# Low-part weight subtractions of the mixer moved from VectorE to GpSimd

**Profile.** One profiled execution on the slowest core, in us unless ns is written; L12 is line 12 of the kernel. 1 busy time (PEld: TensorE's weight loads), 2 busy tenths in 40 slices (PEclk: granted clock), 3 DMA queues, 4 the chain that ended last, 5 costly groups with the idle time before them and its releaser, 6 DMA issues.

```text
span 660.5 us, 9389 instructions
## 1 busy us (share of the span) xinstructions
PE 644.4 (98%) x3210; PEld 525.9 (80%) x3210; DVE 384.2 (58%) x565; ACT 299.2 (45%) x485; POOL 69.0 (10%) x88
## 2 busy tenths in 40 slices
PE   7999999999999999999999999999999999999996
PEld 7887776867777677889888888888888888888885
DVE  3448548655844875985655555555555554463455
ACT  5548337525732853763533333333333433362351
POOL 4402102111210302411000000000000000000002
PEclk8999999999999999999999999999999999999999
DMA  9544223312422235562433333333333123521323
GB/s 279 179 128 121 72 65 92 100 46 81 127 64 64 95 114 174 180 167 68 128 94 97 95 95 95 95 95 95 95 95 95 33 81 101 164 68 53 101 69 127
DMA packets 87111, 69.15 MB, mean 105 GB/s; under 512 B 2266, under 2 KB 76170, under 8 KB 87091
## 3 DMA queue, kind: packets, MB, share of 16 engines
q1 hardware_dynamic: 85618, 63.62, 31.9%
q0 software_dynamic: 1472, 5.26, 2.6%
HBM read 66.76 MB, written 2.12 MB: 104 GB/s over the span
## 4 chain that ended last, share of the span: by engine, by line
PE 87%; ACT 4%; DVE 3%; issue 3%; POOL 1%; DMA 1%; DVEq 0%; SPq 0%; POOLq 0%; ACTq 0%
PE bank L434 79%; PE bank L515 2%; ACT work L830 2%; PE bank L579 1%; PE bank L445 1%; PE bank L504 1%; DMA gains<-in_norm_mix_pre_dram 1%; PE bank L567 1%; PE bank L505 1%; DVE work L1168 1%; DVE ws L1051 1%; POOL ws L360 1%; ACT work L885 0%; DVE work L1141 0%; PE bank L557 0%
## 5 line engine op out<-in xcount | busy, mean ns | idle before, releaser
L434 PE MATMUL bank<-hT,ws 128*128 128x512 f32 (+1 forms) x1872 | 412.4, 376 | 3.4 <-DVE work L1186 2.6
L434 PEld LDWEIGHTS bank<-hT,ws 128*128 128x128 f32 x1872 | 327.9, 188 | 64.1 <-issue 4.1
L434 PE MATMUL bank<-ws,yT 128*128 128x512 f32 x720 | 166.7, 390 | 0.3 <-PE bank L434 0.3
L434 PEld LDWEIGHTS bank<-ws,yT 128*128 128x128 f32 x720 | 134.3, 188 | 28.5 <-issue 1.1
L1051 DVE TENSOR_TENSOR ws<-raw,ws 128x1024 fp32r<-128x1024 f32 x85 | 103.4, 1218 | 5.7 <-ACT ws L771 5.2
L771 ACT ACTIVATE ws<-raw 128x1024 fp32r<-128x1024 f32 x88 | 92.4, 1052 | 17.7 <-PE bank L434 14.0
L1330 DVE TENSOR_TENSOR ws<-raw,ws 128x1024 fp32r<-128x1024 f32 x22 | 26.9, 1224 | 51.2 <-ACT ws L1011 51.2
L988 ACT ACTIVATE gains<-bank,conv 128x512 f32<-128x512 f32 x22 | 17.1, 779 | 75.0 <-PE bank L434 75.0
L1011 ACT ACTIVATE ws<-raw 128x1024 fp32r<-128x1024 f32 x22 | 23.3, 1057 | 56.2 <-PE bank L434 56.2
L988 ACT ACTIVATE rot<-bank,conv 128x512 f32<-128x512 f32 x22 | 17.1, 779 | 67.7 <-PE bank L434 67.7
L1307 DVE SCALAR_TENSOR_TENSOR gains<-bank,conv,gains 128x511 f32<-128x511 f32 x22 | 16.5, 750 | 52.8 <-ACT gains L988 52.8
(11 more groups left out here) (111 smaller groups left out, 492.3 us busy)
## 6 DMA issues: line engine op xcount, KB each, us to landing
raw<-in_w_up_dram SPq DMA_DIRECT2D x44, 512.0 KB, 3.8
raw<-in_w_in_dram SPq DMA_DIRECT2D x28, 512.0 KB, 4.1
raw<-in_w_down_dram SPq DMA_DIRECT2D x22, 512.0 KB, 3.8
raw<-in_w_out_dram SPq DMA_DIRECT2D x16, 512.0 KB, 3.5
xs<-in_x_dram SPq DMA_DIRECT2D x4, 512.0 KB, 6.4
work<-bias_vectors POOLq DMA_DIRECT2D x4, 512.0 KB, 4.0
work<-in_decay_dram POOLq DMA_DIRECT2D x4, 512.0 KB, 4.5
out_dram<-work SPq DMA_DIRECT2D x4, 256.0 KB, 2.1
```

The costliest lines, as they stand in the source:

```text
L434: return nc.tensor.matmul(dst, st, mv, start=start, stop=stop)
```

**Timings so far.**

| | before |
|---|---|
| time, median of 2 runs | 662.37 us (662.24 to 662.5) |
| profiled execution, its own time | 662.24 us |
| span of that execution in the trace | 660.5 us |
| mean granted TensorE clock | 0.996 of full |
| TensorE busy (PE) | 644.4 us, 98% |
| VectorE busy (DVE) | 384.2 us, 58% |
| ScalarE busy (ACT) | 299.2 us, 45% |
| GpSimd busy (POOL) | 69.0 us, 10% |

**Task.**

```python
h = rmsnorm(x, norm_mix_pre[l])
proj = jnp.einsum('bsd,dn->bsn', h, w_in[l])
qa, ka, va, qr, kr, vr, gr = jnp.split(proj, ..., axis=-1)
ya = moba_attention(heads(qa), heads(ka), heads(va), rel_bias)
yr = retention(heads(qr), heads(kr), heads(vr), gr)
#   retention: rotary on q and k, decayed scores, then
#   y = (y - mu) * lax.rsqrt(var + EPS);  silu(g) * y
y = jnp.einsum('bsn,nd->bsd', jnp.concatenate([ya, yr], axis=-1), w_out[l])
x = x + rmsnorm(y, norm_mix_post[l])
h = rmsnorm(x, norm_ffn_pre[l])
u = causal_conv3(jnp.einsum('bsd,df->bsf', h, w_up[l]))
a, b = jnp.split(u, 2, axis=-1)
x = x + rmsnorm(jnp.einsum('bsf,fd->bsd', gelu(a) * b, w_down[l]), norm_ffn_post[l])
```

**Change tried.**

`POOL_TO` goes from 3 to `OUT0 + 2` (30), so that GpSimd makes the low parts of units 0 to 29 (all of w_in and the first two of w_out). GpSimd's list gets those `split_lo` calls between its other work, `mixer_turn` on VectorE loses them, and TensorE waits for `w_lo_pool` there. `ret_norm` on VectorE moves behind the bias of step 5, and TensorE's `ret_turn_out` from step 7 to step 6.

```diff
--- before.py
+++ after.py
@@ -78,7 +78,7 @@
     return max((m + 1 for m in range(n) if slot_of(m) == slot_of(n)), default=0)
 
 
-POOL_TO = 3
+POOL_TO = OUT0 + 2
 
 
 def lo_count(n):
@@ -387,29 +387,37 @@
                 pool.wait_ge(sin_done, 2 * i + side + 1)
                 nc.gpsimd.tensor_tensor(rotc, rotc, rots, ALU.add).then_inc(rotated, 1)
 
-            def double_keys(keys, hi, signal, i):
+            def double_keys(keys, hi, signal, i, last_lo):
 
 
                 pool.wait_ge(hi, 2 * i + 1)
+                pool.wait_ge(w_lo_pool, lo_count(last_lo))
                 for h in range(2):
                     own, other = slice(HD * h, HD * h + HD), slice(HD * (1 - h), HD * (1 - h) + HD)
                     nc.gpsimd.tensor_copy(keys[other, h, :], keys[own, h, :]).then_inc(signal, 1)
                     pool.wait_ge(signal, 2 * i + h + 1)
 
-            pool.wait_ge(w_lo_pool, POOL_TO)
             for i in range(PAIRS):
                 if i:
                     pool.wait_ge(a_biased, 8 * i)
                 pool.dma_start(btab, window(bias_dram, 2 * i, 2)).then_inc(btab_loaded, 16)
-                double_keys(ksA, aq_hi, aq_double, i)
+                if i:
+                    split_lo(NU * i + 2)
+                split_lo(NU * i + 3)
+                double_keys(ksA, aq_hi, aq_double, i, NU * i + 3)
+                split_lo(NU * i + 4)
                 if i:
                     pool.wait_ge(r_decayed, 8 * i)
                 pool.dma_start(dtab, window(decay.tensor, 2 * i, 2)).then_inc(dtab_loaded, 16)
+                split_lo(NU * i + 5)
                 if i:
                     group_rstd(i - 1)
                 rotary_sum(i, 0)
-                double_keys(ksR, rq_hi, rq_double, i)
+                split_lo(NU * i + 6)
+                double_keys(ksR, rq_hi, rq_double, i, NU * i + 6)
                 rotary_sum(i, 1)
+                split_lo(NU * i + 7)
+                split_lo(NU * i + 8)
             group_rstd(PAIRS - 1)
 
             pool.wait_ge(h_rows, ST)
@@ -467,8 +475,8 @@
             def project(i, j, m0, m1):
 
                 if m0 == 0:
+                    pe.wait_ge(w_lo_pool, at_turn(lo_count, j, i, NU))
                     first = isinstance(i, int) and i == 0
-                    pe.wait_ge(lo_sem(j) if first else w_lo, at_turn(lo_count, j, i, NU))
                     if j == 0 and not first:
                         pe.wait_ge(cos_done, 2 * i)
                     if j == 1 and not first:
@@ -599,7 +607,7 @@
                         moba_values(i, first)
                     if u == 1 and not first:
                         ret_rows(i - 1)
-                    if u == 7 and not first:
+                    if u == 6 and not first:
                         ret_turn_out(i - 1)
                     if 4 <= u < 11 and u % 2 == 0:
                         moba_mix(i, u // 2 - 2, first)
@@ -1196,13 +1204,9 @@
                         moba_stack(i, 0)
                     if r == 6:
                         moba_stack(i, 1)
-                    if r % 3 == 2 and not (r == 2 and first):
-                        split_lo(r // 3 + 2, i, NU)
                 for u in range(12):
                     if 1 <= u < 9:
                         normalise(i, u - 1)
-                    if u == 5 and not first:
-                        ret_norm(i - 1)
                     if u < 8:
                         bias_and_max(i, u, first)
                     if not first:
@@ -1210,6 +1214,8 @@
                             ret_center(i - 1)
                         if u == 4:
                             ret_variance(i - 1)
+                        if u == 5:
+                            ret_norm(i - 1)
                         if u == 7:
                             ret_gate(i - 1)
                         if u == 8:
@@ -1222,8 +1228,6 @@
                         rotate(i, QR, first)
                     if u == 9:
                         ret_stack(i, 1)
-                    if u % 3 == 2:
-                        split_lo(u // 3 + 5, i, NU)
                 dve.wait_ge(a_yhi, i + 1)
                 nc.vector.tensor_tensor(y_slice(1, i), bank[YA_BANK][:], f32(y_slice(0, i)), ALU.subtract).then_inc(a_ylo, 1)
```

**After the run.** The edit cost 1.2% of the run time.

| | before | after |
|---|---|---|
| time, median of 2 runs | 662.37 us | 669.36 us (668.76 to 669.96) |
| ratio to before, 95% interval | | 1.0121 (1.0076 to 1.0168) |
| profiled execution, its own time and its span | 662.24, 660.5 us | 670.11, 668.1 us |
| TensorE busy | 644.4 us | 646.5 us |
| VectorE busy | 384.2 us | 369.1 us |

A forecast was written before the change was run, and what follows sets the result against it. TensorE was taken to bound the mixer's four turns, so only its stalls could be won: 662.4 - 4.9 (waits gone) + 1.8 (new waiting for the norm) = 659.3 us, range 656.0 to 664.0.

The forecast's parts named there:

- the new wait for the norm: At the norm's transposes on TensorE, one step earlier: 0.6 us of new waiting in each of three turns, 1.8 us.
- GpSimd's subtractions were long: On GpSimd: 2.41 us per subtraction, twice VectorE's, some 17 us for a turn's seven; TensorE should not wait for them.
- the 1.01 us ahead of the norm at 108.48 us: On VectorE: standing still for GpSimd's rstd while a bias and maximum queue behind; goes when the norm moves behind that bias.
- nearly all of 4.9 us of waits to go: TensorE's waits in the mixer: 2.6 us for the rotary product, 2.3 us at the mix for ScalarE's copy; nearly all go.
- rival for a slower kernel: GpSimd holds rotary sum or doubled keys behind a subtraction, 4 x 3.4 us, 676 us; slower by over 2%: 0.03.
- TensorE bounds the mixer: In the mixer's four turns TensorE sets the end, busy 30.36 of 32 us in 102 to 134 us; only stalls winnable.

**Why the prediction was wrong.**

The forecast was 659.3 us, a little faster; the kernel took 669.36 us, 1.0121 times the time before (1.0076 to 1.0168), outside the range of 656 to 664.

**The main cause.** One GpSimd subtraction a turn, that of the seventh weight block, 2.47 us long, runs while VectorE applies the group norm, and holds it: 2.36 us instead of 0.68. TensorE's transposes of the norm, which the change asks for one step earlier, wait 2.8 us for it in each of three turns; all waits for the norm went from 0.6 to 8.9 us. With that one subtraction cut to 8 columns, and all else of the change kept, the norm took 0.68 us again and the kernel 1.0015 times the time before. With the two changes of order alone, and the subtractions on VectorE, it took 1.0017.

The order decides who waits for the held norm. With the transposes alone put back to step 7, the kernel took 1.0012 times the time before: TensorE no longer waits for the norm inside the turns. With the norm put back ahead of the bias as well, so that nothing but the subtractions is moved, it took 1.0133 times: the held norm (2.87 us) then keeps the bias back, and TensorE's mix waits 7.2 us where it waited 2.3. So the two changes of order cost little by themselves, and the subtractions cost 1.3% by themselves; the held norm is what the two slow kernels share.

**The step that failed.** The prediction put the new wait for the norm at 0.6 us in each of three turns, 1.8 us, beside the durations of the kernel before: 1.66 us for GpSimd's power and 0.68 us for the norm. It took the norm's duration over into a kernel in which GpSimd runs a subtraction beside it. Without the held norm the wait is 1.1 us a turn (with the two changes of order alone), with it 2.8 us: 8.3 us in place of 1.8. The prediction had seen that GpSimd's subtractions were long, but looked only at whom they delay on GpSimd itself, and at TensorE's use of their results. GpSimd's own list was indeed not late: it had the norm's reciprocal root done at 106.8 us, and the norm began at 109.06 us.

The trace of before had the sign of it, and the prediction misread it. The prediction took the 1.01 us ahead of the norm at 108.48 us for VectorE standing still for GpSimd's reciprocal root. But the root was done at 106.46 us; VectorE was in its scaling of the probabilities, which took 1.49 us at 107.07 us, beside GpSimd's rotary sum of 1.30 us at 107.04. The same operation and shape took 0.42 us at 110.88 us with GpSimd idle. Two lines of the kernel before:

```profile
104.78 1.68 POOL L384 TENSOR_TENSOR grstd<-gms,neghalf 128x8 f32<-128x8 f32 x1
...
110.88 0.42 DVE L1177 TENSOR_SCALAR work<-work,rowinv 128x384 f32<-128x384 f32 x1
```

So a hold by GpSimd was already there, and moving the norm behind the bias did not remove it (1.48 us in the changed kernel).

The Trainium skill, "SBUF — State Buffer", section "SBUF: two separate sides", says that VectorE and GpSimd share a pair of SBUF ports as an exclusive lock: whichever of a GpSimd operation and a VectorE operation in a two-port mode, or with two SBUF inputs (this only against a GpSimd operation that reads SBUF), comes first has it for the whole instruction. The traces agree: the norm, with both inputs in SBUF, ended 0.54 us after the subtraction; a bias and maximum with one input in PSUM took 0.54 us under the same subtraction, 0.55 us in the kernel before.

**The gain.** The prediction expected nearly all of 4.9 us of waits to go, 2.6 at the rotary product and 2.3 at the mix. The rotary product's fell only to 1.9 us. VectorE no longer makes the low part ahead of it (1.22 us), but another moved subtraction now holds VectorE's negation of the group sums at that place, 1.08 us instead of 0.17:

```profile
98.22 2.39 POOL L360 TENSOR_TENSOR ws<-raw,ws 128x1024 fp32r<-128x1024 f32 x1 [8.05 <-ACT ws L779]
...
99.56 1.08 DVE L1138 TENSOR_SCALAR gneg<-gsum 128x8 f32<-128x8 f32 x1
```

So 0.91 of the 1.22 us is lost again by these rows (this hold was not tried apart), and the first of the three waits fell from 0.85 to 0.62 us. The mix's 2.3 us no longer show, but no run shows that the change removed them: they are missing where TensorE has just stood for the norm, with the two changes of order alone (1.1 us a turn) too; with the transposes back at step 7, 27 subtractions off VectorE, the mix waited 4.1 us. 0.7 us is what the rows show as won, in place of 4.9.

**The rival.** The prediction's rival for a slower kernel named GpSimd's subtractions, but as a delay of GpSimd's own rotary sum or doubled keys (676 us). No TensorE wait on either shows. The side was right, and the mechanism was another: the delay was VectorE's.

**What else.** After the first of the three stalls, with TensorE busy 1.22 of 4 us, the granted clock was 0.63 and 0.52 for 2 us each, 1.7 us lost; the prediction had no term for it. With 3.0 us less at the rotary product and the mix and 8.3 us more at the norm that makes +7.0 us, of the 7.6 us by which the traced execution's span grew.

That TensorE bounds the mixer, and that only its stalls could be won, held: with the transposes back at step 7, VectorE was busy 15.3 us less than before, and the kernel was no faster (1.0012).

**What stays open.** Why the stalls of the second and third loop turn, as long as the first, left the clock at 1.00 in this trace was not tried. What the held norm still costs with the transposes at step 7 was not measured either, as that subtraction was cut short with both changes of order only. The runs show the hold and what lifts it, not the port behind it.

**What to carry to other kernels.**

Before work is moved from VectorE to GpSimd, list what VectorE does in the moments where it will land: a VectorE operation from SBUF to SBUF on TensorE's path can grow by nearly the whole length of the GpSimd operation (here 0.68 to 2.87 us beside one of 2.50 us), and its duration in the old trace no longer holds. Long GpSimd operations belong beside VectorE work like the bias here, which reads PSUM and kept its 0.54 us, or beside slack; moving one by a few steps may only change the victim, as when the held operation became the keys' low part (3.58 us) instead of the norm. Where a held operation stands in its engine's list decides who waits for it: the same moved subtractions cost 1.3% with the norm ahead of the bias, 0.1% with it behind, and 1.2% there with the transposes a step earlier. So undo edits one at a time, and then together.

**What the runs showed of the hardware that was not expected.**

- The hold falls on short operations too: VectorE's negation of eight sums a row (L1138, 128x8) took 1.08 us under a subtraction and 0.17 us without one.
- The hold is not a shared rate: the norm ended 0.54 us after GpSimd's subtraction in the changed kernel, and 0.55 us after (106.56 + 2.87 against 106.38 + 2.50) where it started 0.5 us earlier into it and took 2.87 us.
- The granted clock dipped to about half after some stalls only: 0.63 and 0.52 at 112 to 116 us behind the first stall of the changed kernel, 1.00 behind the next two. With the subtractions moved and both orders as before it dipped twice, to 0.65 and 0.50 at 116 to 120 us and to 0.51 and 0.63 at 236 to 240 us.
